# Moving the further blocks' lists to the second pair, copying the first x in halves, and adding the recurrent states inside the output projection

## What was changed

The lists of further blocks are made in the down product of pair 1 instead of pair 0. The first X is copied in two halves, each by its own count, and the first product begins with the first half. Four of the eight states are made inside the output projection, behind its chunks 1 to 4, and added by GpSimd as before; the other four are made behind it, where TensorE first multiplies the decayed state by the identity and adds the gain to it in PSUM, and ScalarE's copy is the new state. The states have other banks, and the warming matmuls between them are fewer. Left out of the diff are places where only a count is renamed (the last pair's counts are now shared with the copies of the first x).

```diff
@@ -184,7 +184,8 @@
 SPATIAL = (1, 7, 6)
 CATB_B = (0, 1, 6)
 CATB_A = (7, 3, 0)
-STATEB = (0, 1)
+STATEB = (5, 2, 5, 2, 0, 1, 0, 1)
+POOLED = 4
 OUTB = (6, 4)
 HTOK = (3, 5, 0)
...
@@ -557,7 +558,8 @@
                     sp.wait_ge(bmask_ready, 1)
                 elif slot == 6:
                     sp.wait_ge(st_ssmp, 16)
-                    sp.wait_ge(sn_added, NSEQ)
+                    sp.wait_ge(sn_added, POOLED)
+                    sp.wait_ge(sn_copied, NSEQ)
                 elif slot == 7:
                     sp.wait_ge(st_ssms, 16 * NSEQ // 2)
                 load_first(v)
...
@@ -779,8 +781,11 @@
 
                 if b >= 2:
                     pe.wait_ge(sn_copied, b - 1)
+                if b >= POOLED:
+                    mm(ps[:, STATEB[b], :], cn("ident"), s0T[:, b, :], True, False)
                 for g in range(G):
-                    last = mm(ps[:, STATEB[b % 2], g * 256:(g + 1) * 256], bmask[0:TS, g, b, :], xw_sample[0:TS, g * 256:(g + 1) * 256])
+                    last = mm(ps[:, STATEB[b], g * 256:(g + 1) * 256], bmask[0:TS, g, b, :], xw_sample[0:TS, g * 256:(g + 1) * 256],
+                              b < POOLED, True)
                 last.then_inc(sn_mm, 1)
 
             pe.wait_ge(xbc_ready, KC)
...
@@ -890,15 +895,19 @@
                     if m == KC - 1 and i % 2 == 1 and i < KC - 1:
                         last.then_inc(front_used, 1)
                 last.then_inc(out_mm, 1)
-            pe.wait_ge(bmask_ready, 1)
-            add_state(0)
-            add_state(1)
+                if 1 <= m <= POOLED:
+                    pe.wait_ge(bmask_ready, 1)
+                    add_state(m - 1)
+            pe.wait_ge(sn_added, POOLED)
+            add_state(4)
+            keep_warm(3, 1)
+            pe.wait_ge(sn_copied, 4)
             pe.wait_ge(sq_added, KC - 1)
             mm(ps[:, 2, 0:T], cn("ones"), sq[:, 0, :]).then_inc(meansq, 1)
-            for b in range(2, NSEQ):
+            for b in range(5, NSEQ):
                 add_state(b)
-                keep_warm(3, 1)
             pe.wait_ge(sn_copied, NSEQ)
+            keep_warm(3, 2)
 
             for k in range(KC):
                 pe.wait_ge(hp_ready, KC + k + 1)
...
@@ -940,6 +949,8 @@
                     for t in range(NT):
                         last = mm(ps[:, 6 + k // 4, (k % 4) * P:(k % 4 + 1) * P], htok[:, t, k * P:(k + 1) * P],
                                   moe["sel"][:, t, :], t == 0, t == NT - 1)
+                    if isinstance(q, int) and q == 0 and k == KC // 2 - 1:
+                        last.then_inc(half_mm, 1)
                 last.then_inc(x_mm, 1)
 
             def turn_act():
...
@@ -1001,16 +1012,19 @@
                 if serial:
                     wait(pe, comb_added, q * KC)
                     gather(q)
-                pe.wait_ge(x_ready, q + 1)
+                if first:
+                    pe.wait_ge(half_copied, 1)
+                else:
+                    pe.wait_ge(x_ready, q + 1)
                 pe.wait_ge(pick_ready, q + 1)
                 w = (CAP, CAP) if serial else caps(q)
                 split = isinstance(q, int) and PAIRS - UNROLL <= q < PAIRS
-                product(0, 0, X, loads[0:PER // 3], slots[0:PER // 3], w)
+                product(0, 0, X, loads[0:PER // 3], slots[0:PER // 3], w, (lambda: pe.wait_ge(x_ready, 1)) if first else None)
                 if first:
                     turn_table()
                 if not first:
                     wait(pe, comb_added, (q - (0 if serial else 1)) * KC)
-                if isinstance(q, int) and q == 1:
+                if isinstance(q, int) and q == 2:
                     pe.wait_ge(more_read, 1)
                 product(1, 2, X, loads[PER // 3:2 * PER // 3], slots[PER // 3:2 * PER // 3], w, sort_table if first else None,
                         q=q if split else None)
...
@@ -1025,7 +1039,10 @@
                 turn_sel(q)
                 pe.wait_ge(actT_ready, q + 1)
                 wait(pe, y_ready, q)
-                product(2, 4, A, loads[2 * PER // 3:PER], slots[2 * PER // 3:PER], w, further_blocks if first else None,
+                later_middle = None
+                if isinstance(q, int) and q == 1:
+                    later_middle = further_blocks
+                product(2, 4, A, loads[2 * PER // 3:PER], slots[2 * PER // 3:PER], w, later_middle,
                         q=q if split else None)
 
             def last_pair(slots, loads):
...
@@ -1100,6 +1117,7 @@
             def further_blocks():
 
                 pe.wait_ge(oh_ready, 1)
+                pe.wait_ge(comb_added, KC)
                 for q, (l, r) in enumerate([(cn("eidx", NE), oh), (cn("ones", NE), ohb), (cn("ones", NE), oh)]):
                     for p in range(nf):
                         last = mm(ps[:, 2, LW * q:LW * (q + 1)], l, r[0:NE, p, :], p == 0, p == nf - 1)
...
@@ -1276,16 +1294,17 @@
             def copy_state(b):
 
                 act.wait_ge(sn_mm, b + 1)
-                if b >= 2:
+                if 2 <= b < POOLED:
                     act.wait_ge(sn_added, b - 1)
-                A(snew[:, b % 2, :], ps[:, STATEB[b % 2], :], ACT.Copy).then_inc(sn_copied, 1)
+                A(snew[:, b % 2, :] if b < POOLED else s0T[:, b, :], ps[:, STATEB[b], :], ACT.Copy).then_inc(sn_copied, 1)
 
             for m in range(KC):
                 square_x1(m)
-            copy_state(0)
-            copy_state(1)
+                if 1 <= m <= POOLED:
+                    copy_state(m - 1)
+            copy_state(4)
             root(5, rstd)
-            for b in range(2, NSEQ):
+            for b in range(5, NSEQ):
                 copy_state(b)
             modulate(2, SH_F)
             act.wait_ge(logit_mm, 1)
...
@@ -1320,7 +1339,10 @@
                 act.wait_ge(exp_used, q * PER + PER)
                 from_banks(4, "y", y_ready)
 
-            copy_x(0)
+            act.wait_ge(half_mm, 1)
+            A(moe["X"][:, 0:AW], ps[:, 6, :], ACT.Copy).then_inc(half_copied, 1)
+            act.wait_ge(x_mm, 1)
+            A(moe["X"][:, AW:D], ps[:, 7, :], ACT.Copy).then_inc(x_ready, 1)
 
             def act_turn(i):
                 for j in range(UNROLL):
...
@@ -1344,7 +1366,7 @@
                         act.wait_ge(a_tr_half, 1)
                     A(moe["g"][:, h * AW:(h + 1) * AW], ps[:, h, :], ACT.Copy).then_inc(actT_half if h == 0 else actT_ready, 1)
                 act.wait_ge(down_half, 1)
-                A(moe["y"][:, 0:AW], ps[:, 4, :], ACT.Copy).then_inc(y_half, 1)
+                A(moe["y"][:, 0:AW], ps[:, 4, :], ACT.Copy).then_inc(half_copied, 1)
                 act.wait_ge(exp_used, q * PER + PER)
                 A(moe["y"][:, AW:D], ps[:, 5, :], ACT.Copy).then_inc(y_ready, 1)
...
@@ -1757,7 +1779,7 @@
                 for h in range(2):
                     gh, sh = g[:, h * AW:(h + 1) * AW], s[:, h * AW:(h + 1) * AW]
                     if h == 0:
-                        dve.wait_ge(up_half, 1)
+                        dve.wait_ge(half_mm, 2)
                     else:
                         dve.wait_ge(exp_used, q * PER + 2 * PER // 3)
                     gated(V.tensor_scalar(sh, ps[:, 2 + h, :], LIMIT, -LIMIT, ALU.min, ALU.max))
...
@@ -1895,10 +1917,11 @@
                         add_up(q - 1)
                     dve.wait_ge(exp_used, q * PER + 2 * PER // 3 + 1)
                     pick_bias(caps(q + 1), perm, lambda s: (q + 1) * 2 + s)
-                    if first:
+                    second = isinstance(q, int) and q == 1
+                    if second:
                         further_lists()
-                    assert step.n == (OWN + 2 if first else OWN)
-                    if first:
+                    assert step.n == (OWN + 2 if second else OWN)
+                    if second:
                         start = start + 2
 
             turns(dve.Fori, dve_turn)
...
@@ -1982,9 +2005,10 @@
             pool.dma_start(out["ssmpT"], st1).then_inc(st_ssmp, 16)
             for b in range(NSEQ):
                 pool.wait_ge(sn_copied, b + 1)
-                Q.tensor_tensor(s0T[:, b, :], s0T[:, b, :], snew[:, b % 2, :], ALU.add).then_inc(sn_added, 1)
+                if b < POOLED:
+                    Q.tensor_tensor(s0T[:, b, :], s0T[:, b, :], snew[:, b % 2, :], ALU.add).then_inc(sn_added, 1)
                 if b % 2 == 1:
-                    pool.wait_ge(sn_added, b + 1)
+                    pool.wait_ge(sn_added, min(b + 1, POOLED))
                     pool.dma_start(out["ssmsT"][:, b - 1:b + 1], s0T[:, b - 1:b + 1]).then_inc(st_ssms, 16)
             pool.wait_ge(st_ssms, 16 * NSEQ // 2)
             pool.wait_ge(st_ssmp, 16)
```

More of the change, by code:

```diff
@@ L464, in build @@
                              "comb_mm", "comb_added"))
-        up_half, act_half, a_tr_half, actT_half, down_half, y_half = (
-            sem(n) for n in ("up_half", "act_half", "a_tr_half", "actT_half", "down_half", "y_half"))
+        half_mm, act_half, a_tr_half, actT_half, down_half, half_copied = (
```

(5 more changed lines are left out.)

## The computation

```python
def layer(x, c, ssm0, conv0, lp):           # 256 prompt rows, and 8 sequences of 8 sample rows; D_MODEL 1024
    ada = (jax.nn.silu(c) @ lp['w_ada'] + lp['b_ada'])[:, None, :]
    sh_m, sc_m, gt_m, sh_f, sc_f, gt_f = jnp.split(ada, 6, axis=-1)
    h = rmsnorm(x, lp['g_mix']) * (1.0 + sc_m) + sh_m
    mix, ssm_new, conv_new, v_rows = parallel_mixers(h, ssm0, conv0, lp)   # ends in: concat @ lp['w_out']
    x = x + gt_m * mix
    h = rmsnorm(x, lp['g_ffn']) * (1.0 + sc_f) + sh_f
    x = x + gt_f * moe(h, lp)
    return x, ssm_new, conv_new, v_rows

# in ssd(), of the mixers: the new state of each sample sequence is the old one, decayed, plus its own rows' part
    chunk_states = jnp.einsum('bclhn,bhcl,bclhp->bchpn', bh, decay_to_end, xdt)
    states = jnp.concatenate([init_state[:, None], chunk_states], axis=1)
    states = jnp.einsum('bhzc,bchpn->bzhpn', seg_decay(chunk_cs), states)

def moe(h, lp):                             # 320 rows, the top 4 of 32 experts for each
    logits = x @ lp['w_router'] + lp['b_router']
    top_v, top_i = lax.top_k(logits, TOP_K)
    top_w = jax.nn.softmax(top_v, axis=-1)
    ...                                     # rows sorted by expert, in blocks
    def expert_block(args):
        xb, e = args
        g = jnp.minimum(xb @ lp['w_gate'][e] + lp['b_gate'][e], SWIGLU_LIMIT)
        u = jnp.clip(xb @ lp['w_up'][e] + lp['b_up'][e], -SWIGLU_LIMIT, SWIGLU_LIMIT)
        act = g * jax.nn.sigmoid(SWIGLU_ALPHA * g) * (u + 1.0)
        return act @ lp['w_down'][e] + lp['b_down'][e]
```

## Where the time went without the edit

| what | value |
|---|---|
| median of 3 runs | 1199.6 us (1198.51 to 1202.09) |
| the profiled execution: its own time, its span | 1199.98 us, 1198.0 us |
| PE, PEld, DVE, ACT, POOL busy, share of the span | 96%, 45%, 25%, 13%, 3% |
| chain that ended last | PE 75%, DMA 19%, DVE 3%, ACT 2% |
| HBM read, mean rate over the span | 447.99 MB, 377 GB/s |
| start of the output projection's last chunk on VectorE | 218.96 us |
| copy of the first X by ScalarE | 252.38 to 253.40 us |

### One profiled run, no edit

How to read it: one execution, slowest core, us unless ns; L and a number is a source line. 1 busy time by engine, 2 the same in 40 slices (tenths; PEclk the granted TensorE clock), 3 DMA queues, 4 the chain that set the end, 5 groups by cost and what they waited for, 6 DMA issues and landing times.

```text
span 1198.0 us, 15518 instructions
## 1 busy us (share of the span) xinstructions
PE 1145.7 (96%) x6469; PEld 534.2 (45%) x6470; DVE 300.2 (25%) x667; ACT 153.6 (13%) x257; POOL 38.7 (3%) x50
## 2 busy tenths in 40 slices
PE   5999999999999999999999999999999999999995
PEld 2666547554353525252535353535353434444332
DVE  3243423623121212020303030302031212121143
ACT  1342240311010000000000010101010101011002
POOL 1021200400000000000000000000000000000000
PEclk9889999999999999999999999999999999999998
DMA  9573567659999999999999999999999999999992
GB/s 381 224 271 132 207 265 336 228 212 428 382 429 421 427 426 427 426 428 426 427 428 428 428 427 429 427 427 428 429 428 429 429 428 428 429 429 419 429 421 89
DMA packets 38788, 452.67 MB, mean 378 GB/s; under 512 B 4176, under 2 KB 6608, under 8 KB 7632
## 3 DMA queue, kind: packets, MB, share of 16 engines
q1 hardware_dynamic: 37984, 449.31, 89.5%
q0 software_dynamic: 752, 2.60, 0.6%
HBM read 447.99 MB, written 3.91 MB: 377 GB/s over the span
## 4 chain that ended last, share of the span: by engine, by line
PE 75%; DMA 19%; DVE 3%; ACT 2%; issue 1%; SPq 0%; DVEq 0%
PE ps L618 74%; DMA arena<-in_w_exp 18%; DVE arena L1382 2%; ACT arena L1301 1%; DMA arena<-in_w_front 1%; DMA arena<-in_xT 1%; PE ps L996 0%; SPq L516 0%; DVE arena L1788 0%; PE ps L774 0%; DVE arena L1786 0%; DVE arena L1388 0%; DVE arena L1767 0%; PE ps L792 0%; ACT arena L1162 0%
## 5 line engine op out<-in xcount | busy, mean ns | idle before, releaser
L618 PE MATMUL ps<-arena 128*64 128x512 f32 (+9 forms) x6224 | 1116.9, 520 | 41.4 <-DMA arena<-in_w_exp 16.3
L618 PEld LDWEIGHTS ps<-arena 128*64 128x64 f32 (+4 forms) x6224 | 507.1, 147 | 642.1 <-issue 569.2
L1301 ACT ACTIVATE arena<-ps 128x1024 f32<-128x1024 f32 x46 | 45.5, 1022 | 527.5 <-PE ps L618 527.5
L1382 DVE TENSOR_TENSOR arena<-arena 128x1024 f32<-128x1024 f32 (+11 forms) x91 | 72.6, 819 | 55.1 <-ACT arena L1309 16.8
L1724 DVE TENSOR_SCALAR arena<-ps 128x1024 f32<-128x1024 f32 x15 | 18.4, 1223 | 266.3 <-PE ps L618 266.3
L1382 DVE TENSOR_TENSOR arena<-arena,ps 128x320 f32<-128x320 f32 (+2 forms) x116 | 57.1, 495 | 69.1 <-PE ps L618 64.2
L1732 DVE TENSOR_SCALAR arena<-ps 128x1024 f32<-128x1024 f32 x15 | 18.4, 1225 | 185.8 <-PE ps L618 185.8
L1309 ACT ACTIVATE arena<-arena 128x1024 f32<-128x1024 f32 x16 | 16.9, 1057 | 244.5 <-DVE arena L1724 229.1
L1717 DVE COPY arena<-arena 128x64 f32 (+3 forms) x32 | 5.0, 193 | 124.9 <-PE ps L618 124.9
L1710 DVE TENSOR_SCALAR arena<-arena 128x64 f32<-128x64 f32 (+3 forms) x96 | 23.0, 304 | 0.1
L1382 DVE TENSOR_TENSOR arena<-ps,arena 128x64 f32<-128x64 f32 (+10 forms) x39 | 13.2, 355 | 38.2 <-PE ps L618 34.0
(11 more groups left out here) (145 smaller groups left out, 172.6 us busy)
## 6 DMA issues: line engine op xcount, KB each, us to landing
arena<-in_w_exp SPq DMA_DIRECT2D x180, 2048.0 KB, 22.5
arena<-in_w_front SPq DMA_DIRECT2D x38, 1024.0 KB, 9.2
arena<-in_w_exp SPq DMA_DIRECT2D x24, 1024.0 KB, 24.3
arena<-in_s0T SPq DMA_DIRECT2D x1, 2048.0 KB, 14.4
out_ssmsT<-arena POOLq DMA_DIRECT2D x4, 512.0 KB, 6.4
arena<-in_xT SPq DMA_DIRECT2D x1, 1280.0 KB, 6.1
out_yT<-arena SPq DMA_DIRECT2D x4, 320.0 KB, 3.3
arena<-in_vec SPq DMA_DIRECT2D x1, 898.0 KB, 19.2
```

The source lines that it names most:

```text
L618: return pe.matmul(o, l, r, start=start, stop=stop, skip_group_check=True)
L1301: A(moe[name].rearrange("p (a b) -> p a b", a=2), ps[:, bank:bank + 2, :], ACT.Copy).then_inc(done, 1)
L1382: return V.tensor_tensor(o, a, b, op)
```

## Expected

The stream of expert weights was taken to bound the kernel from the first expert pair on. Terms 4.4 - 4.2 - 1.1 - 1.9 + 0.4 gave -2.4, with shorter half-clock stretches -3.2: 1196.4 us, range 1193.3 to 1199.6.

## Measured

About level: a run takes 0.17% less time than it did.

| | before | after |
|---|---|---|
| median, 20 runs each | 1198.78 us (1196.59 to 1202.09) | 1197.37 us (1195.03 to 1201.23) |
| ratio | | 0.9983, 95% interval 0.9976 to 0.9991 |
| span of the profiled execution | 1198.0 us | 1193.2 us |

A forecast was written before the change was run, and what follows sets the result against it.

The forecast's parts named there:

- the mechanism of the lists: Pair 0, 312 to 316 us: moving the further blocks' lists to pair 1 should let the stream's gap close, -1.9 us.
- The gap in pair 1: Pair 1, at the lists' new place: the ring has only about 2 us to spare, a small gap may open, +0.4.
- Halves of x: Before the first product: copying x in halves removes TensorE's 1.11 us of waiting, -1.1 us.
- what four states cost inside the projection: Output projection, which keeps TensorE full: about 1.1 us for a state alone, so four states add 4.4.
- the shorter norm: Behind the projection: VectorE's norm shrinks by 6.3 us with GpSimd quiet, but the router ends only some 4.2 earlier.
- The clock: Two halved-clock stretches may shorten, a little more gain: the sum goes from -2.4 to -3.2 us.
- GpSimd and VectorE: Second norm: VectorE's two large multiplications take 2.82 us each beside GpSimd's adds, 1.49 in the first norm without them.

## Afterwards

### Why the prediction was right, and where a step was not

The forecast was 1196.4 us, between 1193.3 and 1199.6, or 3.2 us less than before. Measured were 1197.37 us and a ratio of 0.9983, so 2.0 us less. The time lies in the range and on the side that was forecast, but that says little about the parts: the range holds the time before as well (1198.78). Ahead of the first product the forecast was a gain, 0.9 us and with the clock 1.7, and the profile shows a loss of 1.2; behind it the lists gave more than forecast. That two errors of opposite sign left the gain only a third too small is luck. What was right is the mechanism of the lists.

- **Main cause.** The gain comes from the lists of further blocks. In pair 0 they made TensorE release units of the full ring too late, and the stream of expert weights, which sets the end, fell 2.3 us short. Moved to pair 1 alone they brought 1196.74 us against 1199.33 (0.9982, or 2.2 us), as much as the whole change, and the gap in the stream (279 and 164 GB/s) became 434 and 418 GB/s. The forecast had 1.9 us for this and 0.4 us to be lost in pair 1, 1.5 net.
- **The gap in pair 1.** The forecast took the gap of pair 0 for the last one and gave the ring some 2 us to spare in pair 1. Neither is so. Before, the stream fell 0.5 us short in pair 1 too; in the whole change it fell 0.3 us short there and 0.5 in pair 2, so the loss grew by 0.3 us, near the 0.4 of the forecast, but not as a gap in pair 1. And the ring took up about 5 us in pair 1, an estimate: the lists' 3.75 us and 1.7 us for 3.4 us of half clock left a gap of 0.3 us, and with 6.8 us of half clock one of 1.6. In pair 0 the same 5.4 us left 2.3, so about 3 us were taken up. (The forecast read the half clock there as about 4 us, worth 2; it was 3.4, worth 1.7.) How large the gap in pair 1 is goes by chance, with the half clock. With the lists in pair 2 instead (and the first x in halves, states as before) the time was 1194.81 us, 0.9956 of before, and the median was 2.1 us below the same kernel with the lists in pair 1; its six runs lay within 1.4 us of each other, the eleven of the other within 7.
- **Halves of x.** Forecast -1.1. Alone they measured 1197.99 against 1199.33 (0.9989, 0.9976 to 1.0001), and the stage from the transposes to the first product went from 17.22 to 16.03 us.
- **The step that failed: what four states cost inside the projection, set against the shorter norm.** The forecast was 4.4 us against 4.2, and so nothing. Alone, the change of the states made the kernel 2.3 us slower (1.0019, 1.0008 to 1.0029). Of that 1.2 us came ahead of the first product; the rest came behind it, where in its profile the half clock behind the lists lasted 6.8 us instead of 3.4. Two sizes were off. A chunk of the projection with a state behind it recurs each 5.56 us instead of 4.31 (VectorE's first piece of work on it starts at 200.43, 205.99 and 211.55 us, then at 215.86 and 220.16), so a state costs 1.25 us and not 1.1: 5.0 in all. And the part behind it shrank by 3.9 us, from 18.33 to 14.45. VectorE's six multiplications did shrink by 6.3 us as forecast (10.81 to 4.48), but ScalarE, which has to copy states 5 to 7 at 2.12 us each before its modulations, then ended last.
- **The clock.** The forecast gave 0.8 us for shorter stretches of half clock. The opposite came: before, the half clock fell at 233 to 236 us, into the router, where it cost nothing: the part from the last chunk to the transposes behind the router took 18.3 us with it, and just as much in three profiles (the lists moved alone, one of lists and halves, and one with dense matmuls in the lists' old place) that have no half clock there. In the whole change it fell at 242 to 246 us, into the ranks and the gather, which took 17.3 us instead of 16.0, with no new wait of TensorE. That is 1.3 us, all that the halves had won. It came in both profiles of the whole change, but not with the states changed alone, and why it falls there is open.
- **The sum in company.** From the last turn of the modulation to the first product the whole change takes 76.28 us against 75.09 before (+5.0 - 3.9 + 1.3 - 1.2), so states and halves together lose 1.2 us, and from there to the end it took 941.24 against 943.49. That the states' part costs time in company too is shown by the stages (2.4 us), not by the times: without it the kernel measured 0.9992, 0.9994 and 0.9974 of before in three sets of runs, with it 0.9983 and 0.9979. Part of the reason is the gap in pair 1, which two of three profiles of that kernel (lists and halves) had and neither of two of the whole change; whether that is chance or follows from where the first part ends is open.
- **GpSimd and VectorE.** That VectorE is slower beside GpSimd was read rightly: 2.82 us for a multiplication beside GpSimd's adds, 1.49 without. The Trainium skill's page "GPSIMD Engine Reference", section "Key points", says that GpSimd shares its SBUF interfaces with VectorE and that they contend when a VectorE instruction has two inputs in SBUF. The trace agrees, in these numbers.

### What to carry to other kernels

Where a full ring feeds a stream that sets the end, look for the last moment at which the stream stood still, and count side work of TensorE by what it does to that moment: small matmuls cost their own time and, in most profiles here, that of a half clock behind them, and a pair or two later, when the ring has gained room, the same work can cost next to nothing. Work moved into a stage that one engine fills costs its full time there, while relief of another engine behind it counts only up to the engine that ends last next. And where the clock's half-speed stretches differ from run to run, compare kernels stage by stage between fixed rows before trusting a difference of two microseconds between medians.

### What the runs showed of the hardware that was not expected

- Behind the same lists of small matmuls the half clock (1.2 GHz instead of 2.4) lasted 3.4 us in some profiles and 6.8 us in others, and in two of seven profiles with the lists in pair 1 it didn't come at all. TensorE was busy through the lists each time. The Trainium skill's page "TensorE: Matmul & The Clock Gate", section "What's actually happening", calls the number of slow matmuls at a kernel's start "run-variable" for one and the same kernel. The traces show the like far behind the start: 0, 6.8 and 6.8 us behind the lists in three profiles of one kernel. Nine dense matmuls of 128 rows in the lists' old place drew none, but that is one profile, and the lists drew none in some, so it is not shown that dense work is safe.
- A part that the change doesn't touch, from the start to the last turn of the modulation, ended between 175.5 and 181.7 us in eleven profiles. That is three times the effect under study. The half clock goes with it: in that part it lasted 10.2 us in the soonest profile and 23.8 in the latest.
- Dense matmuls of 4.1 us in pair 0, with the lists in pair 1, made the kernel 3.5 us slower than the lists in pair 1 alone (1.0011 of before against 0.9982). The ring in pair 0 let only 1.3 us of them through, but in pair 1 the gap behind the lists was 2.4 us, against 0.3 us behind the same lists and as long a half clock without the filler: room used up in one pair was missing in the next.
